# Up projection of the MLP: two of its three split products as one 512-column product, summed afterwards

## What was changed

The high and low parts of the activations stand side by side in one tile (hT_hl), so one product with the high weights covers 512 columns: columns 0 to 255 of the bank are high x high, columns 256 to 511 high x low. The product with the low weights goes to columns 0 to 255. The eight high products of a block come first and then its eight low ones. Each block now has a bank of its own, so a step uses all four banks 4 to 7, and a unit waits for the convolution of the same half of the step before. ScalarE copies columns 256 to 511 of both banks of a half to SBUF (up_l, which lies in hT), VectorE adds them to columns 0 to 255 in place, and then the taps follow. In ScalarE's order the weight copies stand between these steps: one behind the first half's copy, one behind the second half's taps.

```diff
-        hT_h = sb("hT_h", [P, KT, SEQ], F32R)
-        hT_l = sb("hT_l", [P, KT, SEQ], F32R)
+        hT_hl = sb("hT_hl", [P, KT, 2, SEQ], F32R)
+        hT_h, hT_l = hT_hl[:, :, 0], hT_hl[:, :, 1]
...
+        up_l = hT[:, 0:4, :]
...
                 def mlp(s, par, this, u, turn=0):
 
-                    bank = 4 + 2 * par
-                    high(u, turn)
-                    high(u + 1, turn)
-
-                    if not (isinstance(s, int) and s < 2):
+                    early = isinstance(s, int) and s < 2
+                    if early:
+                        high(u, turn)
+                    else:
                         act.wait_ge(F["g_low"], base["g_low"] + s - 1)
                     for half in range(2):
                         unit_done(act, layer, this + half, turn)
+                        if not (isinstance(s, int) and s < 1):
+                            act.wait_ge(F["up_summed"], base["up_summed"] + (s - 1) * 2 + half + 1)
+                        act.activation(up_l[:, 2 * half:2 * half + 2, :],
+                                       ps[:, 4 + 2 * half:6 + 2 * half, SEQ:512], ACT.Copy
+                                       ).then_inc(F["low_half"], 1)
+                        if half == 0:
+                            high(u + early, turn)
+                        act.wait_ge(F["up_summed"], base["up_summed"] + s * 2 + half + 1)
                         for j in range(2):
                             f = bass.ds(s * 2 + (half * FT + j), 1)
                             act.activation(cv[par][:, 2 * half + j, :],
-                                           ps[:, bank + half, j * 256:(j + 1) * 256],
-                                           ACT.Identity, bias=conv[:, 3, f],
-                                           scale=conv[:, 2, f]).then_inc(F["tap2"], 1)
+                                           ps[:, 4 + 2 * half + j, 0:SEQ],
+                                           ACT.Identity, bias=conv[:, 3, f], scale=conv[:, 2, f]
+                                           ).then_inc(F["tap2"], 1)
                     down_early = isinstance(s, int) and s == 1
+                    if not early:
+                        high(u + 1, turn)
                     if down_early:
                         high(u + 2, turn)
...
-                def up(s, par, u, turn=0, first=False):
+                def up(s, u, turn=0, first=False):
 
                     for half in range(2):
                         slot, high = unit(u + half, turn)
-                        if half == 0:
-
-                            if not (isinstance(s, int) and s < 1):
-                                pe.wait_ge(F["conv_done"], base["conv_done"] + (s - 1) * 4)
+                        if not (isinstance(s, int) and s < 1):
+                            pe.wait_ge(F["conv_done"], base["conv_done"] + (s - 1) * 4 + 2 * half + 2)
                         for j in range(2):
-                            o = ps[:, 4 + 2 * par + half, j * 256:(j + 1) * 256]
+                            bank = 4 + 2 * half + j
...
                             for k, c in enumerate(cols):
-                                mm = split_product(o, wh[:, high, c], wl[:, slot, c],
-                                                   hT_h[:, k, :], hT_l[:, k, :], k == 0,
-                                                   k == KT - 1)
+                                pe.matmul(ps[:, bank, :], wh[:, high, c],
+                                          hT_hl[:, k].rearrange("p a n -> p (a n)"),
+                                          start=k == 0, stop=False, skip_group_check=True)
+                            for k, c in enumerate(cols):
+                                mm = pe.matmul(ps[:, bank, 0:SEQ], wl[:, slot, c], hT_h[:, k, :],
+                                               start=False, stop=k == KT - 1,
+                                               skip_group_check=True)
                         mm.then_inc(w_used, 1)
...
                 def mlp(s, par):
-                    bank = 4 + 2 * par
-                    for tap, name, before in ((1, "tap1", "tap2"), (0, "conv_done", "tap1")):
-                        d = 2 - tap
-                        for i in range(4):
-                            half, j = divmod(i, 2)
-                            f = bass.ds(s * 2 + (half * FT + j), 1)
-                            o = cv[par][:, i, d:SEQ]
-
-                            dve.wait_ge(F[before], base[before] + s * 4 + (2 * half + 2 if tap else i + 1))
-                            stt(o, ps[:, bank + half, j * 256:j * 256 + SEQ - d],
-                                conv[:, tap, f], o, ALU.mult, ALU.add).then_inc(F[name], 1)
+                    for half in range(2):
+                        pair = slice(2 * half, 2 * half + 2)
+                        dve.wait_ge(F["low_half"], base["low_half"] + s * 2 + half + 1)
+                        up_s = ps[:, 4 + 2 * half:6 + 2 * half, 0:SEQ]
+                        tt(up_s, up_s, up_l[:, pair, :], ALU.add).then_inc(F["up_summed"], 1)
+                        dve.wait_ge(F["up_summed"], base["up_summed"] + s * 2 + half + 1)
+                        for tap, name, before in ((1, "tap1", "tap2"), (0, "conv_done", "tap1")):
+                            d = 2 - tap
+                            for i in (2 * half, 2 * half + 1):
+                                f = bass.ds(s * 2 + (half * FT + i - 2 * half), 1)
+                                o = cv[par][:, i, d:SEQ]
+                                dve.wait_ge(F[before], base[before] + s * 4 + i + 1)
+                                stt(o, ps[:, 4 + i, 0:SEQ - d], conv[:, tap, f], o, ALU.mult,
+                                    ALU.add).then_inc(F[name], 1)
```

More of the change, by code:

```diff
@@ L139 @@
     "wo_done": 3, "x_mid": 4, "tap2": 4 * STEPS, "tap1": 4 * STEPS, "conv_done": 4 * STEPS,
+    "low_half": 2 * STEPS, "up_summed": 2 * STEPS,
     "silu": STEPS, "prod": STEPS, "g_high": STEPS, "g_low": STEPS,
@@ L1296, in up @@
                                         pe.wait_ge(F["xT_high"], base["xT_high"] + 7 + k // 4)
[L1297 to L1300, removed]
+                                    pe.matmul(ps[:, bank, 0:SEQ], wl[:, slot, c], hT_h[:, k, :],
+                                              start=k == 0, stop=False, skip_group_check=True)
                                 for k, c in enumerate(cols):
@@ L1303, in up @@
                                         pe.wait_ge(F["xT_low"], base["xT_low"] + 7 + k // 4)
-                                    pe.matmul(o, wh[:, high, c], hT_l[:, k, :], start=False,
-                                              stop=k == KT - 1, skip_group_check=True)
+                                    pe.matmul(ps[:, bank, :], wh[:, high, c],
+                                              hT_hl[:, k].rearrange("p a n -> p (a n)"),
+                                              start=False, stop=k == KT - 1,
+                                              skip_group_check=True)
                                 continue
                             for k, c in enumerate(cols):
-                                mm = split_product(o, wh[:, high, c], wl[:, slot, c],
-                                                   hT_h[:, k, :], hT_l[:, k, :], k == 0,
-                                                   k == KT - 1)
+                                pe.matmul(ps[:, bank, :], wh[:, high, c],
+                                          hT_hl[:, k].rearrange("p a n -> p (a n)"),
+                                          start=k == 0, stop=False, skip_group_check=True)
+                            for k, c in enumerate(cols):
+                                mm = pe.matmul(ps[:, bank, 0:SEQ], wl[:, slot, c], hT_h[:, k, :],
+                                               start=False, stop=k == KT - 1,
+                                               skip_group_check=True)
                         mm.then_inc(w_used, 1)
@@ L1320, in down @@
                          name="down_done" if last else None, turn=turn)
-                up(0, 0, unit_gate(0), first=True)
-                up(1, 1, unit_gate(1))
-                up(2, 0, unit_gate(2))
+                up(0, unit_gate(0), first=True)
+                up(1, unit_gate(1))
+                up(2, unit_gate(2))
                 down(0, 0, unit_gate(2) + 2, first=True)
@@ L1328, in _ @@
                         s = LOOP_FROM + j
-                        up(turn * 2 + s, s % 2, unit_gate(s), turn)
+                        up(turn * 2 + s, unit_gate(s), turn)
                         down(turn * 2 + (s - 2), s % 2, unit_gate(s) + 2, turn=turn)
```

## What the kernel has to compute

```python
D_MODEL, SEQ, DEPTH, D_FF, CONV_WIDTH = 1024, 256, 2, 2816, 3

def reference(x, ...):
    for i in range(DEPTH):
        ...                                       # attention groups, output projection
        h = rms_norm(x, ffn_norm[i])
        u = causal_depthwise_conv(h @ w_up[i], conv_w[i], conv_b[i])
        x = x + (jax.nn.silu(u[..., :D_FF]) * u[..., D_FF:]) @ w_down[i]
        x = x + (p[i] @ ple_proj[i]) * jax.nn.sigmoid(x @ ple_gate[i])
    return x
```

## The kernel as it stood

| | |
|---|---|
| median of 3 runs | 695.02 us (694.48 to 695.28) |
| profiled execution: time, span | 695.29 us, 693.5 us |
| granted TensorE clock | 1.0 |
| TensorE busy (matmul) | 679.1 us, 98% of the span |
| weight loads busy | 614.0 us, 89% |
| VectorE, ScalarE, GpSimd busy | 347.7, 397.2, 392.0 us |
| chain that ended last | PE 86%, DVE 5%, ACT 4% |

### Its profile

One profiled execution on the slowest core, in us unless ns is written; L12 is line 12 of the kernel. 1 busy time (PEld: TensorE's weight loads), 2 busy tenths in 40 slices (PEclk: granted clock), 3 DMA queues, 4 the chain that ended last, 5 costly groups with the idle time before them and its releaser, 6 DMA issues.

```text
span 693.5 us, 11414 instructions
## 1 busy us (share of the span) xinstructions
PE 679.1 (98%) x4452; PEld 614.0 (89%) x4452; DVE 347.7 (50%) x574; ACT 397.2 (57%) x582; POOL 392.0 (57%) x214
## 2 busy tenths in 40 slices
PE   7999999999999999999999999999999999999997
PEld 5988988799999999998879889878999999999985
DVE  5867867745333333335268587666363333333333
ACT  5669774665555555555364787746655555555542
POOL 5423201159888888887820132013798877777781
PEclk9999999999999999999999999999999999999999
DMA  9951232655555555553395421154555555555411
GB/s 316 382 189 61 65 118 74 228 183 181 184 189 189 190 188 189 193 190 102 103 320 187 142 92 70 62 182 126 181 184 184 185 188 191 191 190 191 163 30 61
DMA packets 74436, 115.05 MB, mean 166 GB/s; under 512 B 2336, under 2 KB 58272, under 8 KB 74144
## 3 DMA queue, kind: packets, MB, share of 16 engines
q1 hardware_dynamic: 73248, 111.75, 48.1%
q10 hardware_dynamic: 1152, 2.81, 1.1%
HBM read 113.51 MB, written 1.05 MB: 165 GB/s over the span
## 4 chain that ended last, share of the span: by engine, by line
PE 86%; DVE 5%; ACT 4%; SPq 1%; DMA 1%; POOL 1%; issue 1%; DVEq 0%; ACTq 0%
PE ps L897 24%; PE ps L898 23%; PE ps L899 23%; PE ps L986 2%; PE ps L1023 2%; PE ps L911 1%; DVE wl L1510 1%; DMA ukv<-w_ukv 1%; PE ps L1006 1%; PE ps L977 1%; PE ps L951 1%; PE ps L1016 1%; SPq L348 1%; POOL wl L438 1%; DVE wl L1779 1%
## 5 line engine op out<-in xcount | busy, mean ns | idle before, releaser
L438 POOL TENSOR_TENSOR wl<-raw,wh 128x2048 fp32r<-128x2048 f32 (+1 forms) x72 | 324.5, 4539 | 87.3 <-ACT wh L565 87.3
L565 ACT ACTIVATE wh<-raw 128x2048 fp32r<-128x2048 f32 (+1 forms) x102 | 185.6, 1828 | 113.3 <-PE ps L899 107.4
L897 PE MATMUL ps<-hT_h,wh 128*128 128x256 f32 x752 | 213.8, 284 | 0.4 <-DVE wl L1510 0.3
L898 PE MATMUL ps<-hT_l,wh 128*128 128x256 f32 x752 | 212.8, 283 | 0.0
L899 PE MATMUL ps<-hT_h,wl 128*128 128x256 f32 x752 | 212.8, 283 | 0.0
L897 PEld LDWEIGHTS ps<-hT_h,wh 128*128 128x128 f32 x752 | 144.2, 192 | 2.5 <-DVE wl L1510 1.1
L898 PEld LDWEIGHTS ps<-hT_l,wh 128*128 128x128 f32 x752 | 144.3, 192 | 0.8
L899 PEld LDWEIGHTS ps<-hT_h,wl 128*128 128x128 f32 x752 | 144.2, 192 | 0.0
L1811 DVE SCALAR_TENSOR_TENSOR pb<-ps,conv,pb 128x255 f32<-128x255 f32 (+1 forms) x96 | 39.7, 476 | 109.2 <-ACT pb L832 109.0
L425 POOL TENSOR_SCALAR st<-st 128x2 f32<-128x2 f32 (+3 forms) x26 | 9.3, 360 | 148.1 <-ACT lat L624 74.6
L1811 DVE SCALAR_TENSOR_TENSOR pt<-ps,conv,pt 128x255 f32<-128x255 f32 (+1 forms) x80 | 33.1, 476 | 97.3 <-ACT pt L832 97.1
(11 more groups left out here) (270 smaller groups left out, 935.7 us busy)
## 6 DMA issues: line engine op xcount, KB each, us to landing
raw<-w_up SPq DMA_DIRECT2D x44, 1024.0 KB, 5.1
raw<-w_down SPq DMA_DIRECT2D x22, 1024.0 KB, 4.9
raw<-w_in SPq DMA_DIRECT2D x16, 1024.0 KB, 9.1
raw<-w_o SPq DMA_DIRECT2D x6, 1024.0 KB, 4.9
raw<-ple_gate SPq DMA_DIRECT2D x6, 1024.0 KB, 4.9
raw<-w_in SPq DMA_DIRECT2D x4, 704.0 KB, 5.3
ng<-norm_gains ACTq DMA_DIRECT2D x2, 1024.0 KB, 6.5
raw<-w_o SPq DMA_DIRECT2D x4, 512.0 KB, 3.6
```

What stands on the lines that cost most here:

```text
L438: pool.tensor_tensor(wl[:, slot, 0:n], raw[:, slot, 0:n], wh[:, u % RING, 0:n].bitcast(F32), ALU.subtract).then_inc(ffn_l_made, 1)
L565: act.activation(wh[:, u % RING, c:n], raw[:, slot, c:n], ACT.Copy).then_inc(h_made, 1)
L897: pe.matmul(dst, a_h, b_h, start=start, stop=False, skip_group_check=True)
L898: pe.matmul(dst, a_h, b_l, start=False, stop=False, skip_group_check=True)
```

## Timing with the edit

The kernel needs nearly the same time, 0.38% more.

The changed kernel takes 697.75 us (median of 6 runs, 697.08 to 698.24) against 695.15 us before (6 runs, 694.48 to 695.5). The ratio is 1.0038, 95% interval 1.0028 to 1.0049: 2.6 us slower, where 4 us faster was forecast.

The account below looks back on a forecast made before the run. The prediction took TensorE to bound the MLP: 695.0 us, less 7.8 us saved by wider matmuls, plus 4 us of stalls at the layers' starts, made 691.2 us. It predicted 691.0 us, range 687.5 to 695.5.

Parts of the forecast that it names:

- TensorE bounds the MLP before the change: MLP loop: TensorE's matmuls follow each other without a gap; a 256-column one holds it 0.12 us, a 512-column one 0.229 us.
- The 512-column products save 0.36 us a step: Up part of an MLP step: TensorE's matmul time falls from 11.52 to 11.17 us, about 0.36 us less.
- GpSimd needs 13.9 us of a 16.7 us step, so the loop keeps pace: MLP loop: GpSimd's three copies of 4.63 us fit in a step of about 16.7 us, so TensorE is not delayed.
- the sum: Whole kernel: 695.0 us, less 7.8 us over 22 steps in two layers, plus 4 us of start stalls, gives 691.2 us.
- VectorE's and ScalarE's added work fits beside TensorE: MLP loop: per half a copy and an add, about 0.7 us each; convolution ends 5 us behind its unit, banks wanted at 11.
- The start of each layer stalls 2 us: Start of each layer's MLP: up(2) waits for its low weight copy and up(1)'s first-half convolution; 2 us a layer, 4 in all.
- this copy's 1.4 us of slack: MLP loop: GpSimd's copy for the second up unit, behind the second half's taps, should end some 1.4 us before it is wanted.
- The strongest way to the other side: MLP loop: second low weight copy misses its slack by 2 us or so; time about 704 us; chance of slower 0.13.

## Looking back

### Why the prediction was wrong

The main cause: the changed matmuls shorten TensorE's own step from 16.98 to 16.61 us, but a second cycle of 16.97 us, which the kernel before had as well, holds the loop. It is GpSimd's three low copies (13.8 us; a low copy is the making of a weight unit's low part), then VectorE's product of the two halves, which ends some 0.55 us behind the last of these copies, ScalarE's high part of the product and its next weight copy (3.18 us together), for which GpSimd's next copy waits. With GpSimd's work lightened (low parts made for half of a unit's columns and zeros put in the other half, about 3.4 us a unit in place of 4.6) the changed kernel took 689.30 us; with the full low copies it takes 697.75 us. On top of that an order on ScalarE delays GpSimd in the first steps of each layer: with one weight copy moved ahead of the taps the changed kernel took 694.28 us.

- *TensorE bounds the MLP before the change.* It did: with GpSimd's work lightened the kernel before took 694.53 us, next to its 695.15 us, and its step stayed at 16.98 us. But it bounded the loop by some 0.01 us a step, no more than these traces tell apart. The group of GpSimd's copies in a loop stretch of 100 us showed 82.8 us busy and 19.1 us idle behind ScalarE's weight copy, together 16.98 us for each of six steps. Busy and idle time of any engine add up to the step; what mattered is that the idle time was one gap a step, and that the work which ended it came behind GpSimd's own third copy. Such a gap is part of a cycle, not slack.
- *The 512-column products save 0.36 us a step.* They do where nothing else holds: 0.37 us (16.98 - 16.61). With GpSimd relieved in both kernels the change is worth 694.53 - 689.30 = 5.2 us.
- *GpSimd needs 13.9 us of a 16.7 us step, so the loop keeps pace.* This is the step that failed. It counted GpSimd's busy time and left out the 3.18 us that it must wait between its third copy and the next first one. 13.79 + 3.18 = 16.97 us, longer than the new TensorE step. So in the loop none of the 0.36 us a step, of which the sum made 7.8 us, arrived: the step went from 16.98 to 16.97 us.
- *VectorE's and ScalarE's added work fits beside TensorE.* In the loop it does: copy, add and the new hand-over of banks are all there in the 689.30 us. The add takes 0.70 us, as estimated.
- *The start of each layer stalls 2 us.* The size was near, the place only partly, so the size is in part luck: TensorE waits 1.1 us for the low copy of up(2), as foreseen, and then 1.0 us for that of the down unit at 189.79 us, which was not. The wait of up(2) for the convolution of up(1)'s first half, also foreseen, was seen with GpSimd relieved: 1.03 us. The wait for the down unit comes from the place of a weight copy on ScalarE, behind the taps of the second half: GpSimd stands 2.03 and 2.14 us for it in the early steps of layer 0, and 2.02 and 2.14 us in layer 1. With that copy moved ahead of the taps the kernel took 694.28 us, 3.5 us less, with a step of still 16.98 us. So this order turns a gain of 0.9 us into a loss of 2.6 us. I had taken this copy's 1.4 us of slack from the steady loop and not from the first steps, where VectorE's low part of the product took 4.35 us beside a GpSimd copy, in place of 0.69 us, with the next add queued behind it.
- *The strongest way to the other side: the second up unit's low copy comes too late, and TensorE stalls 0.6 us in each of 22 steps.* The copy was the right one, but it came late only in the first steps, and that cost 3.5 us and not 13.

Why the product is slow is read from its length. On VectorE the same 128x512 product takes 0.69 us when GpSimd stands still, 4.8 us in the steady loop after the change, where it begins early in a GpSimd copy of 4.6 us, and 2.47 us where that copy takes 2.4 us; in both of the latter it ends some 0.55 us behind GpSimd's copy. Before the change it took 1.46 us, since it began 0.91 us ahead of the copy's end (250.31 + 13.80 = 264.11 us), and it ended 0.55 us behind that too. Here is the product of the kernel before in the loop, then that of the changed kernel beside an idle GpSimd:

```profile
263.20 1.46 DVE L1816 TENSOR_TENSOR pt<-pt 128x512 f32<-128x512 f32 x1
```

```profile
152.86 0.69 DVE L1832 TENSOR_TENSOR pb<-pb 128x512 f32<-128x512 f32 x1 [0.68 <-ACT pb L851]
```

The add, with one operand in PSUM, takes 0.70 us beside the same copies. The Trainium skill, "SBUF — State Buffer", sections "SBUF: two separate sides" and "Who interferes with whom", says that a VectorE instruction with two inputs from SBUF (the memory on the chip that holds the tiles) and a GpSimd instruction that reads SBUF contend for a shared port: the one that starts first holds it for its whole instruction, and the other waits. The Trainium skill also says there that a VectorE instruction with at most one SBUF input, outside the modes that use both of its ports, does not contend with GpSimd. The trace agrees on both: 4.8 us for the product, 0.70 us for the add.

A try to open the cycle, the down unit's weight copy ahead of the product, failed: the changed kernel then took 711.59 us. GpSimd's copies then run beside VectorE's product and beside its low part as well (4.69 and 4.34 us), the add waits behind them, and the step grows to 17.09 us. That is no sign against the cycle, but it shows that moving one link only leads it another way.

What stays open: 0.65 us of the difference between the two profiles lie outside the MLP and were not followed. That the product's operands in SBUF are what makes it wait rests on its lengths above; no variant was tried in which the product does not read both operands from SBUF.

### What to carry to other kernels

Before counting a saving on the bounding engine, look at the idle time of every other engine over one step. Where all of it is spent on a chain of work that begins with that engine's own last instruction, its busy time and this chain are a cycle, and it caps the gain as hard as the bounding engine does. Here two cycles stood at 16.98 and 16.97 us, and shortening one was worth nothing in the loop. Look for VectorE operations on two SBUF operands beside long GpSimd instructions: the profile counts the wait as their busy time, so a length that grows from 0.69 us alone to 1.5 and 4.8 us for the same shape is the sign.

### What the runs showed that was not expected

In the changed kernel with the down unit's weight copy ahead of the product, TensorE stood still for 5.75 us at the end of layer 0, and the granted clock then was 0.50 of full speed, the lower of its two levels (1.2 GHz), for the next 5 us (matmuls of 512 columns 0.43 us apart instead of 0.23): the wait cost some 2.3 us more than its own length, since 11 matmuls lost about 0.2 us each. In the kernel before with the same move TensorE stood for 2.38 us at that place in both layers. In layer 0 the clock behind it stayed at 1.00; in layer 1 it was 0.50 for some 3 us, which cost some 1.7 us. So waits of the same length, at the same place of the program, were followed by either level.
